# Another order of calls on three engines in both attentions of a two-block network

## What was changed

Nothing is computed in another way: every call stays, and the same instructions run. What changes is the order of the calls in the lists of ScalarE, VectorE and TensorE, in both attentions, and two waits are new. `inverse_heads` on GpSimd waits for its own step before, since two sums of squares can now be ready at once. `exp_nsa` on ScalarE waits for the combination four steps back, whose sums of probabilities it overwrites. The order of the loads from HBM stays, and so do the sizes of the buffers. The diff, cut after the first part of each list (the rest moves calls in the same manner; in the order of the parts: GpSimd, ScalarE in NSA and in diff, VectorE in NSA and in diff, TensorE in NSA and in diff):

```diff
@@ -663,6 +663,8 @@
 
                 w = at.stop - at.start
                 pool.wait_ge(sq_free, n)
+                if n > 1:
+                    pool.wait_ge(qrs_ready, n - 1)
                 step(nc.gpsimd.tensor_scalar(ms[:, 0:w], stat[:, at], 1.0 / DH, EPS, ALU.mult, ALU.add))
                 nc.gpsimd.tensor_tensor(rs[:, at], ms[:, 0:w], power[:, 0:w], ALU.pow).then_inc(qrs_ready, 1)
 
@@ -1163,6 +1165,8 @@
 
                 s = nsa_steps[p]
                 act.wait_ge(scored, p + 1)
+                if p >= 4:
+                    act.wait_ge(combined, p - 3)
                 if s[0] == "cmp":
                     v = sc[:, p % 3, 0:8 * NCMP]
                     nc.scalar.activation(v, v, ACT.Exp).then_inc(probs, 1)
...
@@ -1238,9 +1242,9 @@
             enter(ENTRY_NSA, n0)
             split_to(n0 + 2)
             evict_nsa(0)
-            split_to(n0 + 3)
             evict_nsa(1)
             square_k()
+            split_to(n0 + 3)
             split_to(n0 + 4)
             evict_nsa(2)
             square_q(0)
@@ -1254,71 +1258,71 @@
             split_to(n0 + 7)
             evict_nsa(5)
             exp_nsa(0)
+            split_to(n0 + 8)
             square_q(1)
+            exp_nsa(1)
             copy_nsa(0)
-            exp_nsa(1)
-            split_to(n0 + 8)
             copy_nsa(1)
-            evict_nsa(6)
             exp_nsa(2)
             evict_nsa_q(1)
+            split_to(n0 + 9)
             copy_nsa(2)
+            evict_nsa(6)
             exp_nsa(3)
+            evict_nsa(7)
             copy_nsa(3)
-            split_to(n0 + 9)
             exp_nsa(4)
-            evict_nsa(7)
+            copy_nsa(4)
+            exp_nsa(5)
             split_to(n0 + 10)
-            exp_nsa(5)
-            copy_nsa(4)
-            split_to(n0 + 11)
+            exp_nsa(6)
             evict_nsa(8)
+            copy_nsa(5)
             square_q(2)
-            exp_nsa(6)
-            copy_nsa(5)
-            split_to(n0 + 12)
             exp_nsa(7)
...
@@ -1406,46 +1410,46 @@
             evict_diff(2)
             evict_diff(3)
             split_to(d0 + 4 + LEAD)
+            evict_q(0)
             square_qk(1)
-            evict_q(0)
             evict_diff(4)
             exp_scores(0, 0)
             exp_scores(0, 1)
-            copy_probs(0, 0)
-            evict_diff(5)
             split_to(d0 + 5 + LEAD)
             split_to(d0 + 6 + LEAD)
+            evict_diff(5)
             split_to(d0 + 7 + LEAD)
             evict_diff(6)
+            copy_probs(0, 0)
             square_qk(2)
             evict_q(1)
-            evict_diff(7)
             copy_probs(0, 1)
             exp_scores(1, 0)
+            evict_diff(7)
             split_to(d0 + 8 + LEAD)
-            exp_scores(1, 1)
             evict_o(0, 0)
+            split_to(d0 + 9 + LEAD)
             evict_q(2)
             evict_o(0, 1)
             copy_probs(1, 0)
-            split_to(d0 + 9 + LEAD)
+            exp_scores(1, 1)
             evict_diff(8)
             square_o(0)
             evict_diff(9)
             square_qk(3)
...
@@ -2092,42 +2096,42 @@
                         vmask[:, :].unsqueeze(2).to_broadcast(shape), ALU.mult).then_inc(vblk_ready, 1)
 
             stream_to(n0 + 2)
+            reduce_k()
             stream_to(n0 + 3)
-            reduce_k()
             stream_to(n0 + 4)
+            reduce_q(0)
             scale_k()
+            scale_q(0)
             stream_to(n0 + 5)
-            reduce_q(0)
-            scale_q(0)
             evict_nsa_k(0)
-            gates_ready()
             stream_to(n0 + 6)
             nsa_max(0)
             stream_to(n0 + 7)
             nsa_max(1)
             reduce_q(1)
-            nsa_max(2)
-            combine(0)
+            stream_to(n0 + 8)
             evict_nsa_k(1)
             scale_q(1)
+            nsa_max(2)
+            gates_ready()
+            combine(0)
             nsa_max(3)
+            nsa_max(4)
             combine(1)
-            nsa_max(4)
-            stream_to(n0 + 8)
             combine(2)
+            evict_nsa_k(2)
             nsa_max(5)
             combine(3)
             nsa_max(6)
-            evict_nsa_k(2)
             stream_to(n0 + 9)
+            stream_to(n0 + 10)
...
@@ -2272,31 +2276,31 @@
                 step(nc.vector.tensor_scalar(lam_s[:, 5:6], lam_s[:, 4:5], LAM_INIT, None, ALU.subtract))
 
             stream_to(d0 + 0 + LEAD)
+            lambda_diff()
             stream_to(d0 + 1 + LEAD)
             reduce_qk(0)
+            scale_qk(0)
             stream_to(d0 + 2 + LEAD)
-            scale_qk(0)
-            lambda_diff()
+            evict_k(0)
             stream_to(d0 + 3 + LEAD)
-            evict_k(0)
-            reduce_qk(1)
             stream_to(d0 + 4 + LEAD)
             bias_and_max(0, 0)
             bias_and_max(0, 1)
             difference(0, 0)
+            reduce_qk(1)
+            stream_to(d0 + 5 + LEAD)
             scale_qk(1)
-            stream_to(d0 + 5 + LEAD)
+            evict_k(1)
             stream_to(d0 + 6 + LEAD)
-            evict_k(1)
+            reduce_qk(2)
             difference(0, 1)
-            stream_to(d0 + 7 + LEAD)
             bias_and_max(1, 0)
-            reduce_qk(2)
             bias_and_max(1, 1)
             difference(1, 0)
             scale_qk(2)
...
@@ -3043,9 +3047,9 @@
             nsa_half(2, 0)
             nsa_half(2, 1)
             gate_chunk()
-            turn_k(0)
             nsa_half(4, 0)
             turn_gates()
+            turn_k(0)
             nsa_half(4, 1)
             turn_q(0)
             nsa_half(5, 0)
@@ -3053,82 +3057,82 @@
             nsa_half(5, 1)
             nsa_scores(1)
             nsa_half(6, 0)
-            nsa_scores(2)
             nsa_turn(0)
             nsa_half(6, 1)
+            nsa_scores(2)
+            turn_k(1)
+            nsa_half(7, 0)
             nsa_turn(1)
             nsa_values(0)
+            turn_q(1)
             nsa_scores(3)
-            turn_k(1)
             nsa_values(1)
-            turn_q(1)
             nsa_turn(2)
-            nsa_half(7, 0)
             nsa_scores(4)
+            nsa_half(7, 1)
+            nsa_values(2)
             nsa_turn(3)
-            nsa_values(2)
             turn_k(2)
             nsa_scores(5)
-            nsa_half(7, 1)
+            turn_kc(0, 0)
             nsa_values(3)
             nsa_turn(4)
             nsa_scores(6)
             nsa_half(8, 0)
-            turn_kc(0, 0)
+            nsa_half(8, 1)
             nsa_values(4)
+            nsa_turn(5)
             nsa_scores(7)
-            nsa_turn(5)
-            nsa_half(8, 1)
+            nsa_half(9, 0)
             turn_kc(0, 1)
-            nsa_half(9, 0)
+            nsa_values(5)
+            nsa_turn(6)
...
@@ -3290,32 +3294,32 @@
             diff_scores(1, 1)
             diff_values(0, 0)
             diff_in(8)
+            diff_turn(1, 0)
             turn_qk(2)
             diff_values(0, 1)
-            diff_turn(1, 0)
             diff_in(9)
             diff_scores(2, 0)
             diff_scores(2, 1)
+            diff_turn(1, 1)
             diff_values(1, 0)
-            diff_turn(1, 1)
             diff_in(10)
+            turn_qk(3)
+            diff_values(1, 1)
+            diff_turn(2, 0)
             turn_o(0)
-            turn_qk(3)
-            diff_turn(2, 0)
-            diff_values(1, 1)
             diff_scores(3, 0)
             diff_in(11)
+            diff_turn(2, 1)
             diff_scores(3, 1)
-            diff_turn(2, 1)
...
```

More of the change, by code:

```diff
@@ L1256, in _ @@
             exp_nsa(0)
+            split_to(n0 + 8)
             square_q(1)
+            exp_nsa(1)
             copy_nsa(0)
-            exp_nsa(1)
-            split_to(n0 + 8)
             copy_nsa(1)
-            evict_nsa(6)
             exp_nsa(2)
             evict_nsa_q(1)
+            split_to(n0 + 9)
             copy_nsa(2)
+            evict_nsa(6)
             exp_nsa(3)
+            evict_nsa(7)
             copy_nsa(3)
-            split_to(n0 + 9)
             exp_nsa(4)
-            evict_nsa(7)
+            copy_nsa(4)
+            exp_nsa(5)
             split_to(n0 + 10)
-            exp_nsa(5)
-            copy_nsa(4)
-            split_to(n0 + 11)
+            exp_nsa(6)
             evict_nsa(8)
+            copy_nsa(5)
             square_q(2)
-            exp_nsa(6)
-            copy_nsa(5)
-            split_to(n0 + 12)
             exp_nsa(7)
             copy_nsa(6)
+            split_to(n0 + 11)
+            split_to(n0 + 12)
             evict_nsa(9)
@@ L1284, in _ @@
             copy_nsa(7)
+            gelu(0)
+            exp_nsa(8)
+            exp_nsa(9)
             split_to(n0 + 13)
[L1286 to L1289, removed]
             copy_nsa(8)
             copy_gelu(0)
+            split_to(n0 + 14)
+            split_to(n0 + 15)
             evict_nsa(10)
+            cmpk_square()
             square_q(3)
             copy_nsa(9)
```

(131 more changed lines are left out.)

## What the kernel has to compute

```python
x = first_block(...)                                    # two conv + pool layers
for layer in range(2):
    x = x + 0.5 * swiglu(rmsnorm(x, g1), ffn1_w_in, ffn1_w_out)
    hn = rmsnorm(x, mix_norm)
    if layer == 0:                                      # "NSA": 16 query heads, 4 key heads of 64
        q, kc, vc, ks, vs, kw, vw, gates = split(hn @ w_in)
        q, ks, kw = rmsnorm(q), rmsnorm(ks), rmsnorm(kw)        # per head
        kc, vc = rmsnorm(mlp(blocks(kc))), mlp(blocks(vc))      # 15 compressed tokens
        o = g0 * attend(q, kc, vc) + g1 * attend(q, ks, vs) + g2 * attend(q, kw, vw)
        x = x + o @ w_out
    else:                                               # "diff": 8 heads, 2 maps each
        q, k, v = split(hn @ w_in); q, k = rmsnorm(q), rmsnorm(k)   # per head
        a = softmax(q0 k0) - lmbda * softmax(q1 k1)
        x = x + (rmsnorm(a @ v) * 0.638) @ w_out       # 1 - lam_init
    x = x + 0.5 * swiglu(rmsnorm(x, g2), ffn2_w_in, ffn2_w_out)
```

## Baseline

| what | value |
|---|---|
| time, median of 3 | 1283.18 us (1282.92 to 1283.85) |
| profiled execution, span | 1278.9 us |
| TensorE matmul busy | 1245.7 us, 97% of the span |
| TensorE weight load busy | 1107.8 us, 87% |
| VectorE busy | 892.5 us, 70% |
| ScalarE busy | 646.7 us, 51% |
| GpSimd busy | 164.7 us, 13% |
| the chain that ended last | PE 86%, DVE 6%, DMA 4%, ACT 2%, POOL 1%, issue 1% |

### Profiler output for the unedited kernel

The page is one execution under the profiler, slowest core; times in us unless marked ns, Lnnn a source line. Parts: engine busy times, 40 slices in busy tenths (PEclk is TensorE's granted clock), DMA queues, the critical chain, the costliest instruction groups (busy, mean ns, idle before and its releaser), DMA issues.

```text
span 1278.9 us, 19534 instructions
## 1 busy us (share of the span) xinstructions
PE 1245.7 (97%) x7706; PEld 1107.8 (87%) x7706; DVE 892.5 (70%) x967; ACT 646.7 (51%) x838; POOL 164.7 (13%) x216
## 2 busy tenths in 40 slices
PE   6988999999999999989999999999999999999998
PEld 5886899888888899978988888888889998988887
DVE  6879666676666767987766667666667787766665
ACT  5535545554444456864544444444446675644442
POOL 6210100088200120000100002000001221200000
PEclk8999899999999999999999999999999999999999
DMA  9996495455555362324555554655554444456551
GB/s 340 340 347 233 130 323 182 141 199 184 184 189 197 120 216 67 127 72 132 197 184 182 193 195 141 223 198 197 180 185 163 148 148 155 152 188 197 197 197 66
DMA packets 169345, 236.89 MB, mean 185 GB/s; under 512 B 5332, under 2 KB 148864, under 8 KB 168256
## 3 DMA queue, kind: packets, MB, share of 16 engines
q1 hardware_dynamic: 168128, 234.57, 54.5%
q0 software_dynamic: 752, 0.86, 0.3%
q10 hardware_dynamic: 400, 0.56, 0.1%
HBM read 234.92 MB, written 1.05 MB: 185 GB/s over the span
## 4 chain that ended last, share of the span: by engine, by line
PE 86%; DVE 6%; DMA 4%; ACT 2%; POOL 1%; issue 1%; SPq 0%; ACTq 0%; DVEq 0%; POOLq 0%
PE acc L2425 23%; PE acc L2427 12%; PE acc L2461 5%; PE acc L2462 5%; PE acc L2463 5%; PE acc L2443 4%; PE acc L2444 3%; PE acc L2445 3%; DMA region<-in_w_ada_dram 2%; DVE region L1494 2%; DMA raw<-in_w_in_dram 2%; PE acc L2479 2%; PE acc L2962 2%; PE acc L2481 2%; PE acc L2480 2%; PE acc L2375 2%
## 5 line engine op out<-in xcount | busy, mean ns | idle before, releaser
L1487 DVE TENSOR_TENSOR wlo<-raw,whi 128x2048 fp32r<-128x2048 f32 (+1 forms) x201 | 454.1, 2261 | 186.1 <-ACT whi L798 184.6
L798 ACT ACTIVATE whi<-raw 128x2048 fp32r<-128x2048 f32 (+1 forms) x201 | 378.5, 1886 | 179.9 <-PE acc L2463 113.2
L2425 PE MATMUL acc<-hT,whi 128*128 128x512 f32 x1280 | 320.2, 392 | 0.5 <-ACTq L879 0.5
L2425 PEld LDWEIGHTS acc<-hT,whi 128*128 128x128 f32 x1280 | 232.4, 189 | 43.9 <-issue 0.7
L2427 PEld LDWEIGHTS acc<-hT,wlo 128*128 128x128 f32 x1280 | 174.7, 190 | 12.5
L2427 PE MATMUL acc<-hT,wlo 128*128 128x256 f32 x1280 | 178.5, 282 | 0.0
L2461 PE MATMUL acc<-whi,sT_hi 128*128 128x512 f32 x320 | 126.0, 394 | 3.9 <-DVE wlo L1487 2.0
L2462 PE MATMUL acc<-wlo,sT_hi 128*128 128x512 f32 x320 | 125.7, 393 | 0.0
L2463 PE MATMUL acc<-whi,sT_lo 128*128 128x512 f32 x320 | 125.1, 391 | 0.0
L2443 PE MATMUL acc<-whi,hT 128*128 128x256 f32 x416 | 120.2, 289 | 1.1 <-DVE hT L1577 1.1
L2444 PE MATMUL acc<-wlo,hT 128*128 128x256 f32 x416 | 117.6, 283 | 0.0
(11 more groups left out here) (366 smaller groups left out, 1952.7 us busy)
## 6 DMA issues: line engine op xcount, KB each, us to landing
raw<-in_ffn_w_in_dram SPq DMA_DIRECT2D x88, 1024.0 KB, 5.1
raw<-in_ffn_w_out_dram SPq DMA_DIRECT2D x44, 1024.0 KB, 4.9
raw<-in_w_in_dram SPq DMA_DIRECT2D x18, 1024.0 KB, 6.4
raw<-in_diff_w_in_dram SPq DMA_DIRECT2D x12, 1024.0 KB, 5.3
raw<-in_nsa_w_in_dram SPq DMA_DIRECT2D x10, 1024.0 KB, 5.1
proj<-in_w_ada_dram SPq DMA_DIRECT2D x16, 512.0 KB, 8.7
raw<-in_w_out_dram SPq DMA_DIRECT2D x8, 1024.0 KB, 5.1
raw<-in_w_in_dram SPq DMA_DIRECT2D x8, 768.0 KB, 9.8
```

The source lines that it names most:

```text
L798: nc.scalar.activation(whi[:, w % SPL, 0:n], raw[:, r % RAW, 0:n], ACT.Copy).then_inc(hi_ready, 1)
L1487: nc.vector.tensor_tensor(wlo[:, w % SPL, 0:n], raw[:, r % RAW, 0:n], whi_f[:, w % SPL, 0:n], ALU.subtract).then_inc(raw_done, 1)
L2425: nc.tensor.matmul(o, hi[:, kt, cs], hT[:, :, kt, :], start=kt == 0, stop=False)
```

## Measured

Change in run time: +0.30%.

The change made the kernel slower by some 0.3%. Over 22 executions of each, the median went from 1283.71 us (1281.19 to 1291.68) to 1287.61 us (1282.32 to 1298.38); the ratio is 1.0030, with a 95% interval of 1.0016 to 1.0045. The profiled execution of the changed kernel has a span of 1285.9 us, against 1278.9 us before. These spans differ by 7.0 us and the medians by 3.9 us, because the profiled execution of before is an unusually short one: a timed execution is about 1.7 us longer than its span, which gives 1280.6 us for it, and the shortest of the 22 timed ones took 1281.19 us.

The account below looks back on a forecast made before the run. TensorE was taken to bound the kernel where the change acts, its work left alone. Gains of 0.4 us and about 0.8 us, less 0.4 us for new waits and later calls, made 0.8 us: 1282.4 us, range 1278.0 to 1286.8 us.

Parts of the forecast that it names:

- most likely no difference: Whole kernel: a time within 0.2% of before had chance 0.48, faster by over 0.2% 0.31, slower by over 0.2% 0.21.
- TensorE bounds the stretch, at the full clock: Where the change acts, TensorE is busy 153.28 of 157 us in NSA and 107.65 of 108 us in diff, at full clock.
- All that can be won is some 4 us of idle time, and the likely gain is 0.8 us: TensorE's idle time: 3.7 us in NSA, 0.35 us in diff; gains of 0.4 and 0.8 us, less 0.4 us costs.
- The 0.4 us that TensorE waits before the first query turn goes away: In NSA, a 0.4 us wait before a turn, held by VectorE's key eviction, should go.
- The norm step of GpSimd that takes longer beside a low part of VectorE lies off the path: In diff attention, the late 2.18 us step hardly holds TensorE; freeing GpSimd there saves at most 0.35 us.
- The slower side would come by values, combination and exponential that arrive late at TensorE, for 1287 us: Two stalls of some 2 us where a low part went ahead add 4 us; slower by over 0.2% had chance 0.21.
- The lists change little around the compressed branch: In NSA, 1.3 us of waits for ScalarE's copy and 1.1 us for issue lie there, where lists change little.
- The range: Whole kernel: 1278.0 to 1286.8 us around the forecast of 1282.4 us.

## Review

### Why the prediction was wrong

The forecast was 1282.4 us with a range of 1278.0 to 1286.8 us, and most likely no difference. Measured were 1287.61 us, and a ratio of 1.0030 (1.0016 to 1.0045): slower, and outside the range.

**The main cause of the outcome is TensorE's clock, which falls to half in a stretch of small and partly idle work in NSA.** In the profiled execution of the changed kernel the granted clock went from 1.00 to 0.50 at 552 us and at 566 us, for 17.1 us together, and NSA took 5.86 us more than before. With 20 dense matmuls of no use added at the second place, and the new order and both new waits kept, the changed kernel took 1282.59 us (ratio to before 0.9991, 0.9977 to 1.0005), with the clock at 1.00 through NSA in its trace; with 16 added at the first place alone it took 1288.24 us, and the fall at 566 us was there. More work made it faster, which neither waits nor the amount of work explain. So the fall at the second place carries most of the loss. What the first adds was not measured by itself.

The mean granted clock of the single executions says the same of more than one trace. It was 0.987 or lower in 19 of 22 executions of the changed kernel, in 11 of 58 of the kernel before (those timed beside the experiments), and in 1 of 12 with the 20 matmuls. The mean covers the whole kernel and doesn't say where the clock fell.
The Trainium skill has the rule in "TensorE: Matmul & The Clock Gate", section "What's actually happening": the clock is halved by default, and "activity releases the throttle". The traces agree in this much: with matmuls added ahead of the place where the clock had fallen at 566 us, it stayed at 1.00. The first fall, at 552 us, came with no idle time ahead of it in the trace.

Point by point:

- *TensorE bounds the stretch, at the full clock.* This is the step that failed, in its second half. The full clock was read from one execution of the old order and carried over to the new one as if it were a property of the kernel; a fall of the clock stood in the sum at nothing, without a reason. In the changed kernel's trace it was 17.1 us at half clock. TensorE still bounds the stretch; its 7706 matmuls took 7.1 us more busy time.
- *All that can be won is some 4 us of idle time, and the likely gain is 0.8 us.* The mechanism was right and the gain of the order itself was sized too low. NSA took 166.23 us before. In the changed kernel it took 172.09 us, less at most 8.5 us for the 17.1 us at half clock, which is 163.6 us. In the kernel with 20 added matmuls and no fall it took 165.54 us; their 2.4 us, of which some 1.4 us went into idle time, leave 164.5 us. The new order thus gains an estimated 1.7 to 2.6 us at full clock, and the falls take it back and more.
- *The 0.4 us that TensorE waits before the first query turn goes away.* Right: TensorE has no idle time from 444.2 to 552 us in the changed kernel.
- *The norm step of GpSimd that takes longer beside a low part of VectorE lies off the path.* Right. In the diff attention it went from 2.18 to 0.21 us, and the stage took 114.70 us before and 114.67 us after. In NSA the change even made a norm step late, 2.17 us against 0.20 us, and TensorE didn't wait for it. GpSimd's step starts inside VectorE's low part, which reads two operands from SBUF. The Trainium skill says in "GPSIMD Engine Reference", section "Specifications", that GpSimd contends with VectorE for SBUF when an instruction of VectorE has two SBUF inputs; the two late steps in the traces agree with it.
- *The slower side would come by values, combination and exponential that arrive late at TensorE, for 1287 us.* The time was near and the reason was wrong. Idle time of TensorE in NSA fell, from 4.2 us (166 less 161.84) to 3.1 us (172 less 168.90). The clock was not named as a way to the slower side at all.
- *The lists change little around the compressed branch.* Wrong: there the values of step 9 and the turn of step 10 moved behind the last dense chunk, and the scores of steps 11 and 13 moved too. A sign was in the trace of before: TensorE was at its thinnest around this branch, with 3 us idle in 12 us from 556 us on, and the change moved more small steps next to it.
- *The range.* It counted stalls of 2 us and left out an event of some 4 to 8 us that comes in some executions and not in others. The kernel before has 6 of 22 executions above 1288 us. Its one profiled execution has no fall in NSA, but the 58 timed beside the experiments have their mean granted clock on record: the 11 slowest, from 1285.79 us up, have 0.983 to 0.987, and the other 47, up to 1284.92 us, have 0.988 to 0.993. So the clock marks the slow executions of the old order too, though where it fell in them wasn't seen.

What can make the old order as slow is shown for one pair of calls. With the values of one step and a turn of another put behind the last dense chunk, where the change has them (and one combination on VectorE moved to fit), the old kernel took 1288.07 us (ratio 1.0034, 1.0018 to 1.0050), and its trace has a fall of 6.8 us right behind them. With that chunk moved in the new order to stand behind those small steps and ahead of the next scores, the first fall was gone from the trace, but the kernel took 1291.67 us, with a new wait of 1.92 us and a fall of 20.5 us at the second place. So this one move doesn't cure the new order. Why the second place holds its clock in the profiled execution of the old order, whose idle times there are about as long (1.32, 0.36 and 1.09 us against 1.38, 0.82 and 0.46 us), stays open. Chance in single executions plays a part: with the order of the diff attention put back the fall lasted 27.3 us, where the whole change had 17.1 us in two pieces.

### What to carry to other kernels

Where TensorE's work is thin (small columns, short idle times), an order of calls is judged by the granted clock as well as by the waits: look for the stretches with the least dense work, and treat a new neighbour of small steps there as a risk of several microseconds. A single profiled execution at 1.00 doesn't show that the stretch is safe; compare many times, and if they spread by about the price of a fall, try a few dense matmuls of no use in the idle time. Here 20 of them, in another set of runs, brought the changed kernel from the 1287.61 us of its own runs to 1282.59 us.

### What the runs showed of the hardware that was not expected

- The clock fell with TensorE counted as busy all the time: from 444.2 to 552 us the trace shows no idle time of it, and from 547.6 us on only transposes and matmuls of 64 and 30 columns. So a busy share of 100% in the trace did not keep the clock at 1.00 here.
- Only two levels were seen in NSA, 1.00 and 0.50. A fall lasted 3.4 us in one trace and 6.8, 10.2, 20.5 and 27.3 us in others. Its end isn't tied to the start of dense work: in the changed kernel the clock was back at 576.2 us, 4.5 us ahead of the dense output chunks, and in the fall of 27.3 us it was back 3.0 us ahead of them, with small steps running; in the fall of 20.5 us it came back only after 3.8 us of these chunks.
- Adding 2.4 us of matmuls at the idle stretch gave a lower median than the change by 5 us, and the fastest execution of that kernel, 1280.35 us, was below the fastest of before in the same runs, 1281.64 us.
